# Reordering the first transposes of a transformer layer, splitting its row spreads over three stages, and adding matmuls before the last tiles

**Profiler page.** How to read it: one execution, slowest core, us unless ns; L and a number is a source line. 1 busy time by engine, 2 the same in 40 slices (tenths; PEclk the granted TensorE clock), 3 DMA queues, 4 the chain that set the end, 5 groups by cost and what they waited for, 6 DMA issues and landing times.

```text
span 437.5 us, 3985 instructions; the slowest of 8 cores (430.8 to 437.5 us)
## 1 busy us (share of the span) xinstructions
PE 261.9 (60%) x1700; PEld 111.0 (25%) x1700; DVE 139.2 (32%) x264; ACT 51.4 (12%) x134; POOL 34.3 (8%) x40
## 2 busy tenths in 40 slices
PE   2999999999878899566676043332233323333133
PEld 1344444444344654122233011110011100111011
DVE  4423000000642300030081982344432444333444
ACT  1531000000403200000100110000000000000001
POOL 1000000000000000000006021111111111112000
PEclk9999999999989659966596665555555555555556
DMA  8999999969999999999999999999999999999992
GB/s 217 325 353 343 341 332 322 339 219 289 333 339 333 343 346 345 333 346 345 346 340 343 329 342 352 343 351 346 349 349 345 346 342 348 355 342 346 346 319 103
DMA packets 11184, 143.49 MB, mean 328 GB/s; under 512 B 1260, under 2 KB 1644, under 8 KB 2192
## 3 DMA queue, kind: packets, MB, share of 16 engines
q1 hardware_dynamic: 5792, 75.77, 51.3%
q0 software_dynamic: 5040, 67.11, 44.3%
q10 hardware_dynamic: 336, 0.37, 0.5%
HBM read 142.99 MB, written 0.26 MB: 327 GB/s over the span
## 4 chain that ended last, share of the span: by engine, by line
DMA 47%; PE 39%; DVE 9%; issue 3%; ACT 1%; POOLq 0%; POOL 0%; DVEq 0%; ACTq 0%
DMA ring<-in_peer_uv,rows 25%; DMA ring<-in_w_pq 8%; DMA ring<-in_peer_uv,late_rows 8%; PE psum L406 7%; PE psum L414 7%; DMA ring<-in_w_wo 4%; PE psum L373 4%; DVE ring L1120 3%; PE psum L396 3%; PE psum L573 3%; PE psum L691 2%; PE psum L431 2%; PE psum L640 2%; DMA square<-in_rows 2%; PE psum L457 2%
## 5 line engine op out<-in xcount | busy, mean ns | idle before, releaser
L691 PE MATMUL psum<-ring,hT 128*32 128x256 f32 x496 | 58.9, 625 | 130.2 <-ACT hT L824 125.4
L1120 DVE SCALAR_TENSOR_TENSOR ring<-ring,psum 128x2048 f32<-128x2048 f32 x32 | 73.0, 2288 | 103.3 <-DMA ring<-in_peer_uv,rows 100.7
L691 PEld LDWEIGHTS psum<-ring,hT 128*32 128x32 f32 x496 | 18.4, 157 | 170.3 <-ACT hT L824 150.7
L335 POOL DMA_INDIRECT ring<-in_peer_uv,rows x30 | 28.3, 942 | 347.7 <-DVE rows L1099 224.6
L414 PE MATMUL psum<-ring,hT 128*128 128x512 f32 x64 | 34.9, 626 | 0.0
L640 PE MATMUL psum<-ring,qpT 128*32 128x256 f32 x256 | 23.6, 536 | 13.9 <-DMA ring<-in_w_pq 13.4
L406 PE MATMUL psum<-ring,hT 128*64 128x512 f32 x128 | 31.5, 637 | 0.0
L820 ACT ACTIVATE acted<-dot 128x1 f32<-128x1 f32 x32 | 6.5, 205 | 161.9 <-DVE ring L1120 161.9
L963 DVE COPY qp<-psum 128x512 f32<-128x512 f32 x1 | 0.7, 692 | 71.4 <-PE psum L431 71.4
L373 PE MATMUL psum<-square,ckv 36*128 36x512 f32 (+1 forms) x18 | 15.3, 1044 | 7.9 <-DMA square<-in_rows 7.9
L640 PEld LDWEIGHTS psum<-ring,qpT 128*32 128x32 f32 x256 | 9.9, 145 | 27.0 <-DMA ring<-in_w_pq 17.2
(11 more groups left out here) (202 smaller groups left out, 236.3 us busy)
## 6 DMA issues: line engine op xcount, KB each, us to landing
ring<-in_w_ch SPq DMA_DIRECT2D x8, 2048.0 KB, 17.7
ring<-in_w_wo SPq DMA_DIRECT2D x8, 2048.0 KB, 27.8
ring<-in_w_pq SPq DMA_DIRECT2D x8, 2048.0 KB, 35.0
ring<-in_w_b SPq DMA_DIRECT2D x4, 2048.0 KB, 14.9
ring<-in_w_kvq SPq DMA_DIRECT2D x4, 1920.0 KB, 21.7
ring<-in_x_all SPq DMA_DIRECT2D x2, 1024.0 KB, 9.3
ring<-in_w_uk SPq DMA_DIRECT2D x1, 2048.0 KB, 18.0
ring<-in_w_uv SPq DMA_DIRECT2D x1, 2048.0 KB, 17.9
```

The lines of the kernel that those rows point to most:

```text
L335: pool.indirect_dma_start(o, None, table, bass.IndirectOffsetOnAxis(ap=index, axis=0)).then_inc(done, 16)
L691: last = mm(ps[h][rows_of(j), 0:HALF_W], mixing[:, g, :], v_part(g)[:, j, h], start=False, stop=False)
L1120: nc.vector.scalar_tensor_tensor(out=slot("u", g), in0=slot("u", g), scalar=1.0, in1=h1_rows, op0=ALU.mult, op1=ALU.mult, accum_out=dot[:, ...
```

**Old kernel.**

| what | value |
|---|---|
| time, median of 3 runs | 440.37 us (439.74 to 440.37) |
| the profiled execution's own time | 439.26 us |
| its span, slowest core (core 3) | 437.5 us (cores: 430.8 to 437.5) |
| TensorE busy | 261.9 us, 60% |
| VectorE / ScalarE / GpSimd busy | 139.2 / 51.4 / 34.3 us |
| DMA moved | 143.49 MB, mean 328 GB/s |
| mean granted TensorE clock, core 3 | 0.721 |
| chain that ended last | DMA 47%, TensorE 39%, VectorE 9%, issue 3%, ScalarE 1% |

**Task.**

```python
h = layer_norm(concat([meta, x]), ln0_g, ln0_b)
c_q, c_kv, k_rope, b_gate, c_gate, h_conv = split(h @ w_in)
o_attn = mla_attention(c_q, c_kv, k_rope, ...)          # 8 heads, chunk-causal mask
o_conv = b_gate * conv3(c_gate * h_conv)
mixed = concat([rms_norm(o_attn), rms_norm(o_conv)]) @ w_o
h = layer_norm(ALPHA * h + mixed, ln1_g, ln1_b)
q = h @ peer_w_query                                     # 8 heads, two halves each
idx, g = top 16 of the sums of each half's top 16 key scores
f = sum_k (g_k * gelu(expert_u[idx_k] . h)) * expert_v[idx_k]
return layer_norm(ALPHA * h + f, ln2_g, ln2_b)
```

**Change tried.**

- The x tiles are loaded, normalised and handled in the order 0, 1, 2 instead of 2, 0, 1. TensorE transposes all 16 blocks of tile 0 first, and ScalarE alone moves them to hT; then come the own tokens, and then the blocks of tiles 1 and 2, moved by ScalarE (even k) and VectorE (odd k).
- Of the nine row spreads, two stay in the front, three stand in the main loop (ahead of the w_kvq matmuls of i = 2, 4 and 6) and four in the output projection, one ahead of each of project(4) to project(7). The chunks and the block matrix for them have SBUF of their own. ScalarE copies the nine results in three lots (two, three, four).
- VectorE copies the own tokens out of PSUM bank 3, which the spreads of the main loop then use.
- A table load of Sqrt is set off by an activation on eps at the start of ScalarE.
- After the v matmuls of tile 29, TensorE makes 10 matmuls of 128x128 by 256 columns, the result of which nobody reads.

```diff
 UNIT = 2 * D
 BN = 6
 HALF_W = W // 2
+WARM_MATMULS = 10
 class Columns:
...
                  ("iota", TOPK), ("sub_keys", 2 * N_KEYS))
 SPREADS = [(lo, min(512, ROWS.width - lo)) for lo in range(0, ROWS.width, 512)]
 ROW_PARTS = J * len(SPREADS)
+SPREAD_ORDER = (2, 3, 0, 1, 4, 5, 6, 7, 8)
+EARLY_CHUNKS, LATE_CHUNKS = 5, 4
 def order_of_tokens(core):
...
-X_ORDER = (2, 0, 1)
+X_ORDER = (0, 1, 2)
 TILE_WIDTH = {"ch": D, "kvq": 2 * KV_W, "uq": HEADS * D_QK, "b": D, "uk": D, "uv": D, "wo": D, "pq": D}
 N_TILES = {"ch": KT, "kvq": KT // 2, "uq": QT, "b": KT // 2, "uk": 2, "uv": 2, "wo": KT, "pq": KT}
 STREAM = ([("x", 0)] + [item for i in range(KT // 2) for item in ([("ch", i)] + ([("kvq", i // 2)] if i % 2 == 0 else []))]
...
         ln0_scale = sb("ln0_scale", [P, 3, 2])
         ones, eps = sb("ones", [P, P]), sb("eps", [P, 1])
         y, tap = sb("y", [P, CT, T]), sb("tap", [P, CT, T])
+        row_chunks, late_blocks = sb("row_chunks", [ROW_PARTS, 512]), sb("late_blocks", [ROW_PARTS, LATE_CHUNKS * P])
         square = sb("square", [P, KV_RANK])
         mean_sq = sb("mean_sq", [P, 8])
         rms = sb("rms", [P, 8])
...
             hT, (W,), (W,), (W,), (J, P), (TILES, T), (2, N_KEYS), (2, N_KEYS), (2, P), (TOPK * TOPK,))
         hot, cand2, pq = reuse(ckvT, (2, TOPK, TOPK), (TOPK * TOPK,), (2 * D_HALF,))
         h1T, = reuse(qpT, (J, P))
-        row_chunks, row_blocks = square[0:ROW_PARTS, :], ckv[0:ROW_PARTS, :, :].rearrange("p t n -> p (t n)")
+        early_blocks = ckv[0:ROW_PARTS, :, :].rearrange("p t n -> p (t n)")[:, 0:EARLY_CHUNKS * P]
         csb, = reuse(pT, (W,))
         usb, = reuse(prob, (W,))
         meta_part, q_part = reuse(qp, (KV_RANK,), (Q_RANK + D_ROPE,))
...
         vec_step = sem("vec_step")
         eps_set, var_ready, rooted = sem("eps_set"), sem("var_ready"), sem("rooted")
         ln0_scaled, x_normed_act, x_normed_dve = sem("ln0_scaled"), sem("x_normed_act"), sem("x_normed_dve")
-        own_picked, own_ready = sem("own_picked"), sem("own_ready")
+        own_picked, own_copied, own_ready = sem("own_picked"), sem("own_copied"), sem("own_ready")
         stats_spread, stats_folded = sem("stats_spread"), sem("stats_folded")
-        h_turned, hT_even, hT_odd = sem("h_turned"), sem("hT_even"), sem("hT_odd")
+        h_turned, hT_first, hT_even, hT_odd = sem("h_turned"), sem("hT_first"), sem("hT_even"), sem("hT_odd")
         c_copied, u_ready, u_turned, conv_done = sem("c_copied"), sem("u_ready"), sem("u_turned"), sem("conv_done")
         kv_done, q_parted, meta_parted = sem("kv_done"), sem("q_parted"), sem("meta_parted")
         folded, squared = sem("folded"), sem("squared")
...
                     eng.wait_ge(used[kind], min(2 * (i + 1), N_TILES[kind]))
-        spread_banks = (0, 1, 2, 4, 5, 6, 7, 0, 1)
-        assert len(spread_banks) == len(SPREADS)
+        spread_banks = (3, 3, 0, 1, 3, 4, 5, 6, 7)
+        def wait_rows(eng, last_chunk):
+            eng.wait_ge(rows_copied, SPREAD_ORDER.index(last_chunk) + 1)
         def ch_part(k, which, g):
...
         @block.gpsimd
         def _(pool):
             pool.wait_ge(early_loaded, 16)
-            nc.gpsimd.tensor_copy(row_blocks[:, 0:ROW_PARTS * T].rearrange("p (c t) -> p c t", t=T),
-                                  ident[0:ROW_PARTS, 0:ROW_PARTS].unsqueeze(2).to_broadcast([ROW_PARTS, ROW_PARTS, T])
-                                  ).then_inc(blocks_made, 1)
+            for blocks, lo, n in ((early_blocks, 0, EARLY_CHUNKS), (late_blocks, EARLY_CHUNKS, LATE_CHUNKS)):
+                nc.gpsimd.tensor_copy(blocks.rearrange("p (c t) -> p c t", t=T),
+                                      ident[0:ROW_PARTS, J * lo:J * (lo + n)].unsqueeze(2).to_broadcast([ROW_PARTS, J * n, T])
+                                      ).then_inc(blocks_made, 1)
             def gather(o, table, index, done):
                 pool.indirect_dma_start(o, None, table, bass.IndirectOffsetOnAxis(ap=index, axis=0)).then_inc(done, 16)
...
                 if spread_banks[n] in spread_banks[:n]:
                     pe.wait_ge(rows_copied, spread_banks.index(spread_banks[n]) + 1)
-                mm(ps[spread_banks[n]][:, 0:w], row_blocks[:, n * P:(n + 1) * P], row_chunks[:, 0:w],
+                blocks, at = (early_blocks, n) if n < EARLY_CHUNKS else (late_blocks, n - EARLY_CHUNKS)
+                mm(ps[spread_banks[n]][:, 0:w], blocks[:, at * P:(at + 1) * P], row_chunks[:, 0:w],
                    start=True, stop=True).then_inc(rows_spread, 1)
             pe.wait_ge(early_loaded, 16)
             pe.wait_ge(rows_loaded, 16)
             pe.wait_ge(blocks_made, 1)
-            for n in range(len(SPREADS)):
+            for n in SPREAD_ORDER[:2]:
                 spread_rows(n)
             pe.wait_ge(x_normed_act, 1)
+            for k in range(KT):
+                if k >= 4:
+                    pe.wait_ge(hT_first, k - 3)
+                nc.tensor.transpose(ps[4 + k % 4][:, 0:P], slot("x", 0)[:, k * P:(k + 1) * P], ident
+                                    ).then_inc(h_turned, 1)
             for j in range(J):
                 last = mm(ps[3][rows_of(j), :], ident[:, PREV:PREV + T], slot("x", 0)[:, j * W:(j + 1) * W],
                           start=True, stop=True)
...
             pe.wait_ge(x_normed_dve, 2)
-            pe.wait_ge(rows_copied, 7)
             for k in range(KT):
-                if k >= 4:
+                if k < 4:
+                    pe.wait_ge(hT_first, KT - 3 + k)
+                else:
                     pe.wait_ge(hT_even if k % 2 == 0 else hT_odd, (k - 4) // 2 + 1)
-                for t, (lo, n) in enumerate(KEY_TILES):
+                for t, (lo, n) in list(enumerate(KEY_TILES))[1:]:
                     last = nc.tensor.transpose(ps[4 + k % 4][:, lo:lo + n], slot("x", t)[0:n, k * P:(k + 1) * P],
                                                ident[0:n, 0:n])
                 last.then_inc(h_turned, 1)
             def conv_inputs(k):
-                pe.wait_ge(hT_even if k % 2 == 0 else hT_odd, k // 2 + 1)
                 wait_landed(pe, "ch", k)
                 for which in range(2):
                     for g in range(2):
...
                         if what == "kr" and j % 2 == 1:
                             last.then_inc(used["kvq"], 1)
-            pe.wait_ge(rows_copied, len(SPREADS))
+            pe.wait_ge(hT_first, KT)
+            wait_rows(pe, SPREAD_ORDER[1])
             for i in range(KT // 2):
                 conv_inputs(2 * i)
                 conv_inputs(2 * i + 1)
...
                     pe.wait_ge(hT_even, KT // 2)
                     pe.wait_ge(hT_odd, KT // 2)
+                if i in (2, 4, 6):
+                    pe.wait_ge(own_copied, 1)
+                    if i > 2:
+                        wait_rows(pe, SPREAD_ORDER[i // 2])
+                    spread_rows(SPREAD_ORDER[1 + i // 2])
                 latent(2 * i)
                 latent(2 * i + 1)
                 if i % 2 == 1:
...
             for i in range(HPG):
                 last = nc.tensor.transpose(ps[3][:, P + i * P:P + (i + 1) * P], on[:, i, :], ident)
             last.then_inc(o_turned, 1)
-            for n in range(4, CT):
-                project(n)
+            pe.wait_ge(pT_copied, 1)
+            pe.wait_ge(pTm_copied, 1)
+            pe.wait_ge(blocks_made, 2)
+            for n, late in enumerate(SPREAD_ORDER[5:]):
+                spread_rows(late)
+                project(4 + n)
             pe.wait_ge(mixA_ready, 1)
             for n in range(CT, KT):
                 project(n)
...
                         last = mm(ps[h][rows_of(j), 0:HALF_W], mixing[:, g, :], v_part(g)[:, j, h],
                                   start=False, stop=False)
                 last.then_inc(used["v"], 1)
+                if g == LATE[0] - 1:
+                    for n in range(WARM_MATMULS):
+                        mm(ps[2][:, 0:HALF_W], ident, h1_alpha[:, 0:HALF_W], start=True, stop=True)
             g = TILES - 1
...
             act.dma_start(row_chunks[:, :], rows_in[:, :]).then_inc(rows_loaded, 16)
             def copy_rows(n):
-                lo, w = SPREADS[n]
+                chunk = SPREAD_ORDER[n]
+                lo, w = SPREADS[chunk]
                 act.wait_ge(rows_spread, n + 1)
-                nc.scalar.copy(rows_sb[:, lo:lo + w], ps[spread_banks[n]][:, 0:w]).then_inc(rows_copied, 1)
+                nc.scalar.copy(rows_sb[:, lo:lo + w], ps[spread_banks[chunk]][:, 0:w]).then_inc(rows_copied, 1)
             def root(o, mean_square, scale=1.0):
...
                 root(std[0:parts, col:col + 1], mv[0:parts, col, 1:2])
             act.wait_ge(eps_set, 1)
-            for n, (t, copies) in enumerate(zip(X_ORDER, (range(0, 5), range(5, 7), range(7, 9)))):
-                deviation(n + 1, t, KEY_TILES[t][1])
-                if t == 0:
-                    act.wait_ge(ln0_scaled, 1)
-                    nc.scalar.activation(slot("x", 0), slot("x", 0), ACT.Identity, scale=ln0_scale[:, 0, 0:1],
```

(48 more changed lines are left out.)

**Forecast.** The prediction took the kernel to be bound by its loads. It summed 4.1 us for closing the hole near 92 us and 1.0 us at the end to 5.1 us, giving 435.3 us, range 432.8 to 438.6.

**Effect.** New time over old: 0.9944, so faster.

| | before | after |
|---|---|---|
| time, median of 11 runs each | 439.5 us (438.84 to 440.95) | 437.2 us (435.74 to 439.05) |
| ratio after / before, 95% interval | | 0.9944 [0.9928, 0.9961] |
| the profiled execution: time, span of the slowest core | 439.26 us, 437.5 us | 438.13 us, 436.3 us |
| spans of the eight cores | 430.8 to 437.5 us | 431.9 to 436.3 us |

The kernel became faster by 2.3 us, 0.56%. That is inside the range that was given, and less than half of the 5.1 us of the sum.

The account below looks back on a forecast made before the run.

Parts of the forecast that it names:

- the 5.1 us of the sum: Whole kernel: the predicted gain, 4.1 us for the hole in the loads plus 1.0 us at the end.
- The kernel is bound by its loads, and the one hole is near 92 us: Mid-kernel: loads bind, and the only hole, at 92 to 96 us, loses 4.1 us with its edges.
- The loop begins near 30 us, 8 us earlier: Front: with seven of nine spreads (11.9 us) out, the main loop begins near 30 us instead of 38.4 us.
- Two spreads of at most 1.7 us each in the loop: Main loop: two moved spreads, at most 1.7 us each, stand before L431 frees the third kvq tile's ring unit.
- The unit comes free about 5 us earlier: Main loop: the third kvq tile's ring unit, freed at 94.2 us before, comes free about 5 us earlier.
- Enough to close the hole: 4.1 us: Loads near 92 us: the earlier ring unit closes the hole, a gain of 4.1 us.
- The late spreads stand where TensorE waits for w_wo, and cost nothing: Output projection: the four late spreads fall in TensorE's waits for w_wo and cost 0 us.
- The fills give 1 us at the end: Tiles 30 and 31: fills raise the clock; tile 30 starts 0.5 us late, both take 1.9 instead of 3.7 us.
- Slower, if the front becomes a chain through ScalarE and the loop starts no earlier: Front to end: hole stays and widens 2.6 us, fills delay tile 30 by 3.7 us, about 445 us; slower 0.07.

**Why the prediction was right about the direction and wrong about the size.**

**The main cause.** The kernel became 2.3 us faster (439.5 to 437.2 us) because the main loop gives ring units back earlier, so that the load queue stands idle for less time near 92 us: 1.1 us on average over the cores instead of 2.1. Leaving out 7.3 us of TensorE work ahead of that release in the old kernel, with nothing else changed, closed this hole on all cores and gave 1.5 us (ratio 0.9965 [0.9943, 0.9986]); the changed kernel without the ten fill matmuls, on the same chip, gave 1.4 us (0.9969 [0.9952, 0.9986]). Putting five more matmuls ahead of the release made it 7.3 us later, raised the idle share of the loads by 6.2 us on average and the time by 8.5 us. That the time fell inside the stated range is owed to the width of the range, 5.8 us: both terms of the sum, 4.1 us for the hole and 1.0 us for the end, were too large.

**"The kernel is bound by its loads, and the one hole is near 92 us": right.** The loads run at a share near 1.00 nearly everywhere else in mid-kernel. One core of the old kernel shows the same cause: its transposes in the front took 0.53 us for each k from 26.0 us on, where the others took 0.83; its loop began at 33.6 us instead of 38.4 us on the slowest core, the ring unit came free at 87.2 instead of 94.2 us, it had no hole, and its span was the shortest, 430.8 us.

**"The loop begins near 30 us, 8 us earlier": this step failed.** It began at 33.5 us on core 3, the slowest in both profiles, 4.9 us earlier, and 4.1 us earlier on average over the cores (36.8 to 32.6 us). Seven of the nine row spreads, 11.9 us, left the front, but the spreads had been hiding waits. Tile 0 was normalised at 14.75 us, since VectorE waited for its load until 9.08 us. ScalarE alone then needed 5.68 us for 16 blocks. The meta tile, now last, was ready at 23.4 us. The other transposes took 10.0 us, 0.62 us for each k, where 0.83 us had served all three tiles before: splitting a block's transposes did not halve them.

**"Two spreads of at most 1.7 us each in the loop": right, they took 1.05 us each.** But the start's shortfall went straight through. "The unit comes free about 5 us earlier" became 2.3 us on core 3 (94.22 to 91.94 us) and 1.5 us on average. Some 0.5 us of it went to the first 16 instructions of the loop, 6.4 us instead of 5.8 on core 3, and 5.8 instead of 5.3 on average.

**"Enough to close the hole: 4.1 us": mis-sized twice.** The hole on core 3 shrank from 4.1 to 2.2 us. And 4.1 us was the hole of the two worst cores: the mean of the eight was 2.1 us before and 1.1 us after, and one core had none. What a hole costs the slowest core isn't pinned down closer: on another chip, with a mean of 0.9 and a maximum of 2.1 us, closing it wholly was worth 1.5 us, with an interval of 0.6 to 2.5 us.

**"The late spreads stand where TensorE waits for w_wo, and cost nothing": borne out on seven of eight cores.** There TensorE still waits for the last load of w_wo, for 0.3 to 2.0 us. On core 3 its waits there sum to 2.0 us against 5.8 before, and the projection ends 0.9 us earlier. On core 0 it no longer waits, and the projection ends 1.5 us later than before (186.3 against 184.8 us). No run moved the late spreads alone, so their price is not shown.

**"The fills give 1 us at the end": this step failed.** The clock did rise to 1.00 during the fills, and the last tiles' matmuls took about half as long, as had been forecast. But the fills ran 5.3 to 6.7 us and ended later than tile 30's gather landed on seven of eight cores, so tile 30 waited for them: in the old kernel with fills added, 5.91 us of them stand in the chain that ends last. And the two tiles' 3.7 us were not all behind the last landing: on four of the eight cores of the changed kernel the last eight matmuls waited 0.4 to 0.5 us once more for their load. Fills alone in the old kernel measured 1.0021 [0.9997, 1.0045]; on one chip the changed kernel measured 0.9952 with them and 0.9942 without.

**"Slower, if the front becomes a chain through ScalarE and the loop starts no earlier": half of it came.** The chain through ScalarE and the meta tile's scale is there, at the price just told, but it is shorter than the nine spreads were. The price named for this case, about 445 us, isn't the sum of its parts: 440.4 + 2.6 + 3.7 us is 446.7 us.

**What stays open.** With the loop shortened in both, the new front was 1.1 us faster than the old one by the ratios, 0.9941 [0.9920, 0.9963] and 0.9965 [0.9943, 0.9986]; the intervals overlap, so a gain beyond the hole is neither shown nor excluded. The 2.3 us of the main comparison (1.7 to 3.2 us by its interval) is also more than the mean hole shrank, 1.0 us, and more than the hole of core 3 did, 1.9 us, though the interval holds the latter. The holes are read from one trace of each kernel.

**What to carry to other kernels.**

Where a load queue is the bound, work on another engine is worth about the idle time that its late buffer releases cause. Read that idle time on all cores, for the page shows the slowest, and here the slowest had the largest hole; the one closed hole that was measured here came out between the mean and the maximum, too coarsely to tell which counts. When work is taken out of a front, look for what the work was hiding (a load, a normalisation, another engine's evacuations) before counting it as gained. Fill matmuls that raise the clock stand in the same queue as the work they are to speed up: unless they surely end before its data land, they can cost what they bring.

**What the runs showed of the hardware that was not expected.**

The granted clock of the records can read 1.00 while TensorE runs at about half its later pace. In the kernel before it stood at 1.00 on every core in the first 44 us. Yet a spread of 512 columns took 1.70 us in the front (15.32 us for nine), and in the loop of the changed kernel 1.05 us. In the changed kernel on all cores, and in the kernel before on seven of eight, the first 16 instructions of the loop took far longer than the next 16: on core 3 5.8 us before and 6.4 us after, against 3.58 us for the next in both. That row of the kernel before, from the chain of core 3:

```profile
48.71 3.58 PE psum L406 x16
```

The durations, not the records, tell the clock in that stretch. The eighth, core 7, is the one without a hole. Its chain in the front of the kernel before shows transposes in 9.03 us instead of 13.34, and the full pace from the loop's first instruction:

```profile
24.63 9.03 PE psum L396 x48
33.66 3.58 PE psum L406 x16
```

The Trainium skill, page "TensorE: Matmul & The Clock Gate", section "Part 4: PE-mode transpose", says that the full clock does not engage for transpose-mode, which doesn't count as busy in the same way. Seven cores of the kernel before agree: 13.3 us of transposes without a break, and the loop behind them still began slow. On cores 4 and 7 of the changed kernel the clock even fell in the midst of them. The transposes for one k went from 0.42 to 0.62 us at 26.4 us on core 4, and the record fell with them:

```profile
24.00:26.00 2.00, 2.00 (x11) 1.29 (x10) 0.91 (x3) 1.22 (x3) 0.00 (x0) 1.00 0.95 308
28.00:30.00 2.00, 2.00 (x8) 1.12 (x7) 0.76 (x2) 0.75 (x2) 0.00 (x0) 0.50 0.95 311
```

Core 7 of the kernel before differs: there the faster pace came some 1.4 us into the transposes and lasted through the 7.6 us of them that were left. Where the two differ, the measurement decides; why this core did is not shown.

Matmuls that keep TensorE busy can also be followed by a lower clock. Behind five spreads in a row (36 rows, 512 columns, 4.5 to 4.9 us), put into the main loop, the granted clock fell from 1.00 to 0.50 on all eight cores, for 3 to 7 us, though TensorE never paused. A single spread of 1.05 us in the same loop did not do this.

In one pair of cores the loads of one ran above their usual rate while the neighbour's stood. In the kernel before, core 6 had part of its hole from 92 to 96 us, and core 7 moved more than anywhere near it. Windows of core 6, then of core 7:

```profile
92.00:96.00 4.00, 4.00 (x32) 1.32 (x24) 0.00 (x0) 0.00 (x0) 0.00 (x0) 1.00 0.63 189
```

```profile
92.00:96.00 4.00, 4.00 (x17) 2.05 (x18) 0.00 (x0) 0.00 (x0) 0.00 (x0) 1.00 1.00 419
```

Core 7 had moved 334 GB/s from 80 to 88 us. The Trainium skill, page "HBM Reference", section "Specifications (TRN2)", states that two cores of one memory domain share its bandwidth, about 358 GB/s each when both stream, and that a core streaming alone reaches about 425 GB/s. These two rows fit it. Another pair does not: core 0, beside core 1 with its share at 0.08, moved 298 GB/s in the same stretch (share 0.89), and 414 GB/s in the next four microseconds, when core 1 moved 340 again. So that the neighbour's pause was the reason on core 7 is not shown.
